# GLA's first factors and keys ahead of the later decays, a spare bank for the third group member, and 26 weight casts on ScalarE

## The chip, the cores and the metric

The kernel runs on one core of a Trainium2 chip. The metric is the device time of one execution in microseconds, lower is better; three executions of the kernel before are given, and one more was profiled.

## What is computed

A sequence of 512 tokens of width 1024 (fp32) passes through four layers: two of a first block and two of a second one. Cut to what matters here:

```python
# first block, twice
h = rms_norm(x, norm1_g) * (1 + sc1) + sh1
ps = token_shift(h @ w_in)                       # r, k, v, decay and gate features
y_a = rwkv7_time_mix(ps, ...)                    # the wkv stage: a chunked delta rule, 8 heads
y_b = multiscale_pool(z_pool, pool_w)
x = x + gt1 * ((gate_a * (y_a @ proj_a) + gate_b * (y_b @ proj_b)) @ w_out)
x = x + gt2 * ((silu(gate) * up) @ w_down)       # gate, up = h2 @ w_gu
# second block, twice
(gq, gk, gv, gg, ra_f, ra_b, aq, ak, av, gate_a, gate_b) = split(rms_norm(h) @ w_in)
la_f, la_b = log_sigmoid(ra @ w_alpha_up + b_alpha) / 16        # both directions
def gla_chunked(q, k, v, log_a):                 # per head (4), chunk of 64 tokens
    cum = cumsum(log_a); last = cum[-1]
    q_dec, k_intra, k_state = q * exp(cum), k * exp(-cum), k * exp(last - cum)
    o = tril(q_dec @ k_intra.T) @ v + q_dec @ state
    state = state * exp(last) + k_state.T @ v
branch_a = (rms_norm(o_f + o_b) * silu(gg)) @ w_o_gla
branch_b = gqa_attention(rope(q), rope(k), v) @ w_o_attn        # 8 heads, 2 of keys
h = h + rms_norm((sigmoid(gate_a) * branch_a + sigmoid(gate_b) * branch_b) @ w_out)
h = h + rms_norm((silu(gate) * up) @ w_ffn_out)                 # gated feed-forward
h = h + rms_norm(sigmoid(h @ w_ple_gate) * (p @ w_ple_proj))
```

## The kernel before

**Projections.** Activations lie transposed, 128 features by 512 tokens in a tile. Every fp32 product is made of three matmuls at the fast type: the weight block's high part by the input's high part (L420, psum<-in_hi,w_hi), by the input's low part (L421), and the weight's low part by the input's high part (L422). A projection of 1024 inputs is 8 such blocks of 128 by 128 into one PSUM bank. Weights come by SyncE's DMA in chunks of four blocks (256 KB, `raw`), in the order in which PE's program asks for them, into a ring of eight slots. POOL makes the high part of each chunk, `w_hi` (L2241, "the cast"), and then the low part, `w_lo` (L2243); only then does PE take it.

**Banks.** `BANKS` (L285) is `{"lin": (0, 1, 2), "bg": (3,), "aux": (4, 5, 6, 7), "lin2": (0, 1), "bg2": (2, 3)}`. `begin` takes the next bank of a pool in turn and waits until the bank's last reader has evicted it. `group` (L466) runs three projections together, block by block in the order of k (L444, L445, L452), since their inputs become ready one by one: wa, GL and GLV at the head of the first block, two fg and one fu ahead of its feed-forward, ra, gq 0 and gk 0 at the head of the second, pg 0 to 2 ahead of its last gate. All three members take banks of "lin".

**Fills.** `side_jobs` holds projections whose results are needed much later (the gates); `fill(n)` (L476) puts the next n blocks of them into PE's program at places where PE would wait, among them `FILL_CORE` (L63) blocks ahead of each GLA head's core. Their matmuls are L485 to L487, 0.228 us apart, so a block is 0.684 us.

**GLA, in `block2`.** For each of four heads h: `gla_in` projects gq, gk (evicted by ACT at L1336), gv token by token (`token_major`, L808 to L810, four blocks, evicted at L1344), and gg (two projections, evicted as sg at L1354). `gla_decay` makes the cumulative decays: PE gz (L834, two matmuls), ACT Abs, Exp, Ln (L1362 to L1369), DVE sums and scan (L1939 to L1962, into la and ln). `gla_factors` on ACT takes exponentials of them (L1380 to L1384). `gla_keys` on DVE multiplies them into qd and kd (L1976, L1979). `gla_core` on PE transposes kd (L846), makes the scores qd by kd (L853), the states gv by kt (L863, L865), a few blocks of fill, and the outputs from sc, gv, qd and gs (L877 to L881); on DVE it masks scores (L1991 to L2000) and runs the states gs (L2011, L2019), makes the next head's keys, and normalises the outputs into go_hi and go_lo (L1592), which the projections p2a read. PE's order is gz 0, gv 0, gz 1, gg 0, gz 2, gq 1, gk 1, gz 3, gv 1, gg 1, then core 0, inputs of head 2, core 1, inputs of head 3, cores 2 and 3, the rest of the fills, p2a. Each engine runs its own program in order.

**The wkv stage** of the first block has four chunks of tokens, with short matmuls between which PE waits for ACT's and DVE's evictions (mt at L1863, gm at L1236); fills stand between them.

The functions that the change touches:

## Time and profile before

| | |
|---|---|
| three executions | 3856.04, 3855.6, 3849.78 us, median 3855.6 |
| the profiled execution | 3852.76 us, its span 3850.8 us |
| mean granted clock of PE | 0.982 |
| busy, share of the span | PE 96% (3707.2 us), DVE 47%, ACT 22%, POOL 59% |
| chain that ended last | PE 86%, DVE 9%, ACT 3%, DMA 1%, issue 1% |

The span is that of one execution on the core. A busy PE does not mean PE at its peak; the time in which PE is not busy is told by its waits. The chain is followed back from the last instruction, at each step to what released it or to the instruction before it on its engine. The granted clock is a share of PE's full speed of 2.4 GHz.

### The profile page before, as it was taken

The numbers are of one execution on the slowest core, as the hardware profiler recorded it, in microseconds if no ns is written. First come the engines' busy times: TensorE is split into PE (matmuls) and PEld (weight loads), VectorE is DVE, ScalarE is ACT, GpSimd is POOL, SyncE is SP. The second block draws the span as 40 slices with busy tenths as digits, with TensorE's granted clock in tenths as the row PEclk, the third lists the DMA queues.
The fourth block names the chain that finished last, engine by engine and source line by source line (L and its number), as shares of the span: only waits on it lengthen the run. The fifth ranks groups of instructions, "written<-read, shape, count | busy, mean of one in ns | idle before, by whom it ended". The sixth has DMA issues, their size and how long they took to land.

```text
span 3850.8 us, 52946 instructions
## 1 busy us (share of the span) xinstructions
PE 3707.2 (96%) x21300; PEld 3007.9 (78%) x21300; DVE 1803.9 (47%) x2338; ACT 851.9 (22%) x1334; POOL 2275.8 (59%) x2222
## 2 busy tenths in 40 slices
PE   5999999999999999999999999999999999999997
PEld 4887778887787678888887678888778876778886
DVE  5654653234744753124453654523464446453335
ACT  3322110004222110003321532000253225220002
POOL 4613777786513777774656356777645553667773
PEclk9999999999999999998999999999989999999999
DMA  5223444342223443332223132333312331323332
GB/s 187 88 84 108 148 142 145 118 147 77 75 84 108 139 147 109 96 99 64 79 80 118 52 104 83 98 96 98 100 52 83 104 94 55 110 82 98 96 97 70
DMA packets 192483, 386.60 MB, mean 100 GB/s; under 512 B 21488, under 2 KB 21616, under 8 KB 190576
## 3 DMA queue, kind: packets, MB, share of 16 engines
q1 hardware_dynamic: 170064, 338.77, 29.2%
q10 hardware_dynamic: 22176, 44.45, 3.3%
q8 instruction: 170, 2.79, 0.3%
q14 instruction: 73, 0.60, 0.1%
HBM read 362.16 MB, written 20.97 MB: 99 GB/s over the span
## 4 chain that ended last, share of the span: by engine, by line
PE 86%; DVE 9%; ACT 3%; DMA 1%; issue 1%; ACTq 0%; SPq 0%; DVEq 0%
PE psum L420 18%; PE psum L422 18%; PE psum L421 18%; PE psum L485 3%; PE psum L487 3%; PE psum L486 3%; PE psum L507 2%; PE psum L444 2%; PE psum L445 2%; PE psum L452 1%; PE psum L975 1%; PE psum L950 1%; PE psum L604 1%; PE psum L592 1%; PE psum L808 1%; PE psum L809 1%
## 5 line engine op out<-in xcount | busy, mean ns | idle before, releaser
L2241 POOL TENSOR_SCALAR w_hi<-raw 128x512 fp32r<-128x512 f32 x1084 | 745.6, 688 | 1434.4 <-DMA raw<-weight_chunks 1430.8
L2243 POOL TENSOR_TENSOR w_lo<-raw,w_hi 128x512 fp32r<-128x512 f32 x1084 | 1494.3, 1379 | 90.4
L420 PE MATMUL psum<-in_hi,w_hi 128*128 128x512 f32 x1920 | 760.4, 396 | 9.4 <-ACT hs L1319 3.1
L421 PE MATMUL psum<-in_lo,w_hi 128*128 128x512 f32 x1920 | 748.2, 390 | 0.0
L422 PE MATMUL psum<-in_hi,w_lo 128*128 128x512 f32 x1920 | 747.8, 389 | 0.0
L420 PEld LDWEIGHTS psum<-in_hi,w_hi 128*128 128x128 f32 x1920 | 360.8, 188 | 97.6 <-issue 11.1
L421 PEld LDWEIGHTS psum<-in_lo,w_hi 128*128 128x128 f32 x1920 | 360.9, 188 | 79.8 <-issue 6.2
L422 PEld LDWEIGHTS psum<-in_hi,w_lo 128*128 128x128 f32 x1920 | 360.8, 188 | 75.4
L485 PE MATMUL psum<-in_hi,w_hi 128*128 128x512 f32 x576 | 253.9, 441 | 1.5 <-ACT sg L1354 1.5
L486 PE MATMUL psum<-in_lo,w_hi 128*128 128x512 f32 x576 | 225.7, 392 | 0.0
L487 PE MATMUL psum<-in_hi,w_lo 128*128 128x512 f32 x576 | 225.6, 392 | 0.0
L1836 DVE TENSOR_TENSOR hs<-hs,psum 128x512 f32<-128x512 f32 x44 | 30.2, 687 | 299.1 <-PE psum L422 281.9
L2173 DVE TENSOR_TENSOR hs<-psum,rs_t 128x512 f32<-128x512 f32 x88 | 60.8, 691 | 220.4 <-PE psum L422 219.7
L1661 DVE SCALAR_TENSOR_TENSOR ada_col<-ada_col,c_act 128x1024 f32<-128x1024 f32 x80 | 114.9, 1437 | 64.1 <-DMA ada_col<-ada_slabs 61.6
L1319 ACT ACTIVATE hs<-psum 128x512 f32<-128x512 f32 x44 | 26.3, 598 | 531.9 <-PE psum L422 531.8
L485 PEld LDWEIGHTS psum<-in_hi,w_hi 128*128 128x128 f32 x576 | 108.5, 188 | 39.0 <-issue 14.8
L1523 ACT ACTIVATE hs<-hs 128x512 f32<-128x512 f32 x44 | 27.8, 633 | 496.4 <-DVE hs L2173 496.4
L444 PE MATMUL psum<-in_hi,w_hi 128*128 128x512 f32 x288 | 122.4, 425 | 15.1 <-ACT in_hi L1066 6.9
L421 PE MATMUL psum<-hid_lo,w_hi 128*128 128x512 f32 x352 | 136.9, 389 | 0.0
L421 PE MATMUL psum<-h_lo,w_hi 128*128 128x512 f32 x352 | 136.9, 389 | 0.0
L420 PE MATMUL psum<-hid_hi,w_hi 128*128 128x512 f32 x352 | 136.9, 389 | 0.0
L422 PE MATMUL psum<-h_hi,w_lo 128*128 128x512 f32 x352 | 136.9, 389 | 0.0
(421 smaller groups left out, 6759.8 us busy)
## 6 DMA issues: line engine op xcount, KB each, us to landing
raw<-weight_chunks SPq DMA_DIRECT2D x1084, 256.0 KB, 2.6
ada_col<-ada_slabs SPq DMA_DIRECT2D x80, 512.0 KB, 4.1
spill<-gate_st ACTq DMA_DIRECT2D x56, 256.0 KB, 2.7
ada_at<-ada_slabs SPq DMA_DIRECT2D x8, 1024.0 KB, 15.6
gin<-spill ACTq DMA_DIRECT2D x32, 256.0 KB, 3.1
mgs<-spill ACTq DMA_DIRECT2D x32, 256.0 KB, 2.7
sml<-small ACTq DMA_DIRECT2D x4, 1024.0 KB, 5.3
spill<-nt ACTq DMA_DIRECT2D x16, 256.0 KB, 2.6
```

The lines of the kernel that those rows point to most:

```text
L420: pe.matmul(bank[:], wh, hi[:, i, :], start=(i == 0), stop=False)
L421: pe.matmul(bank[:], wh, lo[:, i, :], start=False, stop=False)
L422: ins = pe.matmul(bank[:], wl, hi[:, i, :], start=False, stop=(i == len(blocks) - 1))
L444: pe.matmul(banks[n][:], wh, in_hi[:, k, :], start=(k == 0), stop=False)
L445: pe.matmul(banks[n][:], wl, in_hi[:, k, :], start=False, stop=False)
L485: pe.matmul(bank[:], wh, in_hi[:, k, :], start=(k == 0), stop=False)
L486: pe.matmul(bank[:], wh, in_lo[:, k, :], start=False, stop=False)
L487: ins = pe.matmul(bank[:], wl, in_hi[:, k, :], start=False, stop=(k == DT - 1))
L507: ins = pe.matmul(bank[:, t:t + 1], src[:, t * P:(t + 1) * P], kst[:, K_ONES, 0:1], start=(first and t == 0), stop=last, skip_group_check= ...
L1661: ins = stt(buf[:], buf[:], 1.0, c_act[:], ALU.mult, ALU.mult, accum_out=mods[l][:, m:m + 1])
L2241: ts(w_hi[:, slot, :], raw[:, slot, :], 1.0, 1.0, ALU.mult, ALU.mult).then_inc(sem("chunk_hi"), 1)
L2243: ins = tt(w_lo[:, slot, :], raw[:, slot, :], w_hi[:, slot, :].bitcast(F32), ALU.subtract)
```

## The change

1. The third member of a group takes the bank of "bg" (3) rather than one of "lin".
2. Factors of head 0 move on ACT from behind gg of head 1 to directly behind gk of head 1, and keys 0 on DVE from behind decay 3 to behind decay 1. Decay 2 stands on ACT behind the factors, on DVE behind the keys. Decay 3 moves: on PE (gz 3) and ACT behind gv of head 2, on DVE behind core 0. Factors of a head h also wait for the decay of head h + 1.
3. `FILL_CORE` is (4, 4, 4, 14) rather than (5, 2, 2, 15); nine gate projections rather than eight are side jobs of the cores (72 blocks rather than 64, 14 rather than 8 of them behind the last core), and seven rather than eight of attention.
4. In the wkv stages, 13 chunks of weights per layer have their cast w_hi made by ACT, at places between ACT's evictions (`casts_before`), five chunks ahead of the chunk that PE's last finished job has reached; POOL then waits for `cast_ready` and makes w_lo alone.

```diff
+CAST_LEAD = 5
-FILL_CORE = (5, 2, 2, 15)
+FILL_CORE = (4, 4, 4, 14)
...
+        def scalar_casts():
+            return [s for l in range(len(windows_at)) for s in range(wkv_from[l] + CAST_LEAD + 1, windows_at[l])]
...
             def group(members, key):
-                stepped(members, key, ("lin",) * len(members), "lin")
+                stepped(members, key, ("lin", "lin", "bg"), "lin")
...
# PE, block2
-                side_jobs([(("g2a", l, m), "w_in2", l, N_GA + m) for m in range(DT)], "bg2")
+                side_jobs([(("g2a", l, m), "w_in2", l, N_GA + m) for m in range(DT)]
+                          + [(("g2b", l, 0), "w_in2", l, N_GB)], "bg2")
                 gla_in(l, 0, h_in, 0, 1)
                 gla_decay(l, 2)
-                gla_in(l, 1, h_in, 3)
+                gla_in(l, 1, h_in)
                 lane[0] = "lin2"
                 for h in range(GH):
                     gla_core(l, h)
                     if h + 2 < GH:
-                        gla_in(l, h + 2, h_in)
-                fill(DT * DT)
+                        gla_in(l, h + 2, h_in, second=None if h else 3)
+                fill(DT * (DT + 1))
...
-                side_jobs([(("g2b", l, m), "w_in2", l, N_GB + m) for m in range(DT)], "bg2")
+                side_jobs([(("g2b", l, m), "w_in2", l, N_GB + m) for m in range(1, DT)], "bg2")
...
# ACT
+            def casts_before(job):
+                while cast_done[0] < len(casts) and casts[cast_done[0]] < closed_at[job] + CAST_LEAD:
+                    s = casts[cast_done[0]]
+                    slot = slice(s % RING * CHUNK, (s % RING + 1) * CHUNK)
+                    act.wait_ge(sem(f"chunk_in{s % RING}"), 16 * (s // RING + 1))
+                    af(w_hi[:, slot, :], raw[:, slot, :], ACT.Copy).then_inc(sem("cast_ready"), 1)
+                    act.wait_ge(sem("cast_ready"), passed("cast_ready", s))
+                    cast_done[0] += 1
...
-            def gla_in(l, h, first=None, second=None):
+            def gla_in(l, h, first=None, second=None, factors=None):
...
+                if factors is not None:
+                    gla_factors(l, factors)
                 if first is not None:
                     gla_decay(l, first)
...
                     if h:
                         act.wait_ge(sem("qd_ready"), count("qd_ready", (l, h - 1)))
-                    else:
-                        act.wait_ge(sem("cum_ready"), count("cum_ready", (l, GH - 1, 1)))
+                    act.wait_ge(sem("cum_ready"), count("cum_ready", (l, min(h + 1, GH - 1), 1)))
...
                 gla_in(l, 0, 0, 1)
-                gla_decay(l, 2)
-                gla_in(l, 1, 3)
-                gla_factors(l, 0)
+                gla_in(l, 1, 2, factors=0)
                 for h in range(GH):
                     gla_core(l, h)
                     if h + 2 < GH:
-                        gla_in(l, h + 2)
+                        gla_in(l, h + 2, second=None if h else 3)
                 gates_before(("p2a", l, 0), gate_st2)
-                act.wait_ge(sem("gate_out"), count("gate_out", ("g2a", l, DT - 1)))
+                act.wait_ge(sem("gate_out"), count("gate_out", ("g2b", l, 0)))
...
# DVE, block2
-                for h in range(GH):
-                    gla_decay(l, h)
+                gla_decay(l, 0)
+                gla_decay(l, 1)
                 gla_keys(l, 0)
+                gla_decay(l, 2)
                 for h in range(GH):
                     gla_core(l, h)
+                    if h == 0:
+                        gla_decay(l, 3)
...
# POOL
+                if s in casts:
+                    pool.wait_ge(sem("cast_ready"), count("cast_ready", s))
+                else:
+                    pool.wait_ge(sem(f"chunk_in{s % RING}"), 16 * (s // RING + 1))
+                    ins = ts(w_hi[:, slot, :], raw[:, slot, :], 1.0, 1.0, ALU.mult, ALU.mult)
+                    ins.then_inc(sem("chunk_hi"), 1)
+                    pool.wait_ge(sem("chunk_hi"), passed("chunk_hi"))
```

**How the rows move.** The line numbers of the changed kernel are some 8 to 30 higher. On PE, at the end of the first group (wa, GL, GLV) and the projection behind it, before:

```order
L452 MATMUL psum0<-in_lo_51,w_hi_52 128x512
L452 MATMUL psum1<-in_lo_51,w_hi_52 128x512
L452 MATMUL psum2<-in_lo_51,w_hi_52 128x512
L420 MATMUL psum0<-in_hi_50,w_hi_52 128x512
L421 MATMUL psum0<-in_lo_51,w_hi_52 128x512
```

and in the changed kernel:

```order
L460 MATMUL psum0<-in_lo_51,w_hi_52 128x512
L460 MATMUL psum1<-in_lo_51,w_hi_52 128x512
L460 MATMUL psum3<-in_lo_51,w_hi_52 128x512
L428 MATMUL psum2<-in_hi_50,w_hi_52 128x512
L429 MATMUL psum2<-in_lo_51,w_hi_52 128x512
```

The third member has moved from bank 2 to bank 3, and the projection behind the group from bank 0 to bank 2.

On ACT, behind head 1's gk in the first layer, before (ln3 is decay 3, gv1 the values of head 1; factors 0, which write la and dsc0, follow a few rows further down, behind sg1):

```order
L1336 ACTIVATE gk1_146<-psum2 128x512
L1362 ACTIVATE ln30_159<-psum6,col_55 128x512
L1362 ACTIVATE ln31_160<-psum7,col_55 128x512
L1366 ACT_TABLE_LOAD
L1366 ACTIVATE ln30_159<-ln30_159 128x512
L1366 ACTIVATE ln31_160<-ln31_160 128x512
L1369 ACT_TABLE_LOAD
L1369 ACTIVATE ln30_159<-ln30_159,eps_68 128x512
L1369 ACTIVATE ln31_160<-ln31_160,eps_68 128x512
L1344 ACTIVATE gv1_148<-psum0 128x256
L1344 ACTIVATE gv1_148<-psum1 128x256
```

and in the changed kernel, from gk on (the evictions of gv1 follow behind four more rows: the second Exp of decay 2, a load and two Ln):

```order
L1360 ACTIVATE gk1_146<-psum0 128x512
L1405 ACT_TABLE_LOAD
L1405 ACTIVATE la0_151<-ln00_153 128x512
L1407 ACTIVATE ln00_153<-ln00_153 128x512
L1409 ACTIVATE dsc00_174<-dsc00_174 128x3
L1405 ACTIVATE la1_152<-ln01_154 128x512
L1407 ACTIVATE ln01_154<-ln01_154 128x512
L1409 ACTIVATE dsc01_175<-dsc01_175 128x3
L1388 ACTIVATE ln20_157<-psum4,col_55 128x512
L1388 ACTIVATE ln21_158<-psum5,col_55 128x512
L1392 ACTIVATE ln20_157<-ln20_157 128x512
```

Between gk1 and the first gv1, decay 3 has gone, and factors 0 and decay 2 (ln2) have come, with one table load for both of their exponentials.

On DVE, between the outputs of core 0 (go_lo) and the scores of core 1 (sc), before:

```order
L2039 TENSOR_TENSOR ot_173<-ot_173,sg0_149 128x512
L1590 CAST go_hi_140<-ot_173 128x512
L1592 TENSOR_TENSOR go_lo_141<-ot_173,go_hi_140 128x512
L1991 TENSOR_TENSOR sc_167<-psum4,kst_56 128x512
L1997 TENSOR_TENSOR sc2_168<-psum5,kst_56 128x512
```

and in the changed kernel:

```order
L1962 TENSOR_SCALAR la1_152<-psum5,col_55 128x512
L1969 TENSOR_TENSOR la0_151<-la0_151,ln30_159 128x512
L1971 SCALAR_TENSOR_TENSOR la0_151<-keep2_139,la0_151 128x512
L1975 TENSOR_TENSOR ln30_159<-la0_151 128x512
L1987 TENSOR_TENSOR dsc30_180<-ln30_159,la0_151 128x3
L1969 TENSOR_TENSOR la1_152<-la1_152,ln31_160 128x512
L1971 SCALAR_TENSOR_TENSOR la1_152<-keep2_139,la1_152 128x512
L1975 TENSOR_TENSOR ln31_160<-la1_152 128x4x127
L1980 TENSOR_SCALAR ln31_160<-la1_152 128x4
L1982 TENSOR_TENSOR dsc31_181<-la1_152 128x3
L1985 TENSOR_TENSOR dsc31_181<-dsc31_181,la1_152 128x3
L2014 TENSOR_TENSOR sc_167<-psum4,kst_56 128x512
```

The twelve rows of decay 3 (eleven shown, one like the first stands ahead of them) have come between core 0's last output and core 1's first score.

## Rows read from the trace of the kernel before

**Rows 1.** The waits of PE; columns: engine line, waited for; us in total, times, longest.

```profile
PE psum L846 <- DVE kd L1979: 9.2, 2, 4.7
PE psum L579 <- DVE mt L1863: 8.0, 8, 1.5
...
PE psum L420 <- DVE go_lo L1592: 5.3, 2, 2.8
...
PE psum L420 <- ACT hs L1319: 3.1, 2, 1.6
PE psum L420 <- ACT mg L1553: 3.1, 2, 1.6
PE psum L420 <- ACT wa L1145: 2.1, 2, 1.0
...
PE psum L485 <- ACT sg L1354: 1.5, 2, 0.7
...
PE psum L877 <- DVE gs L2019: 0.6, 1, 0.6
```

**Rows 2.** Windows of PE at L846/L853: length, busy (instructions), granted clock, DMA share, GB/s.

```profile
1868.69:1873.69 5.00, 5.00 (x24) 0.52 0.02 3
1922.68:1925.34 2.66, 2.66 (x25) 1.00 0.31 83
2907.16:2911.51 4.35, 4.35 (x24) 0.61 0.00 0
```

**Rows 3.** Windows of ACT: decay 3, then factors 0 (same columns).

```profile
1837.09:1843.89 6.80, 6.64 (x8) 1.00 0.11 35
1860.32:1864.70 4.38, 4.21 (x7) 1.00 0.27 67
```

**Rows 4.** Timeline of ACT: start, duration, line, operation, [idle before <-releaser].

```profile
1836.03 0.60 ACT L1336 ACTIVATE gk<-psum 128x512 f32<-128x512 f32 x1 [3.67 <-PE psum L422]
...
1841.12 1.28 ACT L1369 ACT_TABLE_LOAD   x1
...
1845.91 0.38 ACT L1344 ACTIVATE gv<-psum 128x256 f32<-128x256 f32 x1 [1.18 <-PE psum L810]
...
1910.67 0.39 ACT L1344 ACTIVATE gv<-psum 128x256 f32<-128x256 f32 x1 [2.50 <-PE psum L810]
```

**Rows 5.** Groups of PE from 1833 to 1850 us: the two matmuls of gz 3 (two records each).

```profile
L834 PE MATMUL psum<-ra,sml 16*128 16x512 f32 x4 | 1.1, 640 | 0.0
```

**Rows 6.** Windows: length; busy PE, PEld, DVE, ACT, POOL; clock, DMA share, GB/s.

```profile
1818.88:1830.17 11.29, 11.29 (x50) 8.52 (x49) 10.97 (x10) 8.27 (x10) 10.94 (x9) 1.00 0.29 93
1844.63:1850.80 6.17, 6.17 (x44) 5.79 (x44) 5.86 (x10) 0.87 (x3) 0.00 (x0) 1.00 0.13 42
...
1917.90:1929.20 11.30, 11.30 (x64) 9.88 (x63) 4.10 (x7) 6.31 (x12) 10.88 (x11) 1.00 0.19 58
1924.72:1932.07 7.35, 7.35 (x38) 6.10 (x36) 6.76 (x13) 4.72 (x8) 4.51 (x5) 1.00 0.12 37
```

**Rows 7.** Timeline of DVE: core 1's first instruction.

```profile
1924.72 0.69 DVE L1991 TENSOR_TENSOR sc<-psum,kst 128x512 f32<-128x512 f32 x1 [22.47 <-PE psum L853]
```

**Rows 8.** Timeline of PE: core 1's first output matmul.

```profile
1932.22 0.35 PE L877 MATMUL psum<-sc,gv 128*128 128x128 f32 x1
```

**Rows 9.** Windows around the first projection p2a, layers 0 and 1 (same columns).

```profile
2032.00:2036.00 4.00, 3.25 (x10) 2.67 (x11) 0.60 (x1) 1.91 (x2) 1.95 (x3) 0.74 0.49 144
...
3069.40:3073.40 4.00, 4.00 (x18) 3.33 (x19) 0.69 (x1) 1.92 (x2) 1.91 (x2) 1.00 0.40 136
```

**Rows 10.** Groups of ACT by shape: a copy of the casts' size.

```profile
L1530 ACT ACTIVATE in_hi<-x 128x512 fp32r<-128x512 f32 x16 | 10.1, 632 | 26.0 <-DVE x L2083 25.8
```

**Rows 11.** Timeline of ACT in the wkv stage, first slot of a cast.

```profile
176.13 0.60 ACT L1114 ACTIVATE gate_st<-psum 128x512 f32<-128x512 f32 x1 [0.30 <-PE psum L487]
```

**Rows 12.** Timeline of POOL: its cast of chunk 38.

```profile
163.86 0.62 POOL L2241 TENSOR_SCALAR w_hi<-raw 128x512 fp32r<-128x512 f32 x1 [0.59 <-DMA raw<-weight_chunks]
```

**Rows 13.** The page's DMA issues: KB each, median us from issue to landing.

```profile
raw<-weight_chunks SPq DMA_DIRECT2D x1084, 256.0 KB, 2.6
```

More of the change, by code:

```diff
@@ L288, in emit @@
         windows_at = []
+        wkv_from = []
+        closed_at = {}
+        def scalar_casts():
+            return [s for l in range(len(windows_at)) for s in range(wkv_from[l] + CAST_LEAD + 1, windows_at[l])]
         def ada_in_ffn(l, mm):
@@ L382, in close @@
                 closed[name] = len(closed)
+                closed_at[name] = len(chunks)
                 for s in touched:
@@ L743, in block1 @@
                 fill(FILL_PREP[l])
+                wkv_from.append(len(chunks))
                 for c in range(NCH):
@@ L1104, in _ @@
             stored = [0]
+            casts = scalar_casts()
+            cast_done = [0]
+            def casts_before(job):
[6 more added lines that the diff above has]
+                    cast_done[0] += 1
             def gates_before(job, stage):
+                casts_before(job)
                 while stored[0] < len(side_order) and closed[side_order[stored[0]]] < closed[job]:
@@ L2230, in pool_window @@
                 pool.wait_ge(sem("pooled_ready"), passed("pooled_ready", (l, d)))
+            casts = set(scalar_casts())
             for s in range(len(chunks)):
@@ L2238, in _ @@
                 slot = slice(s % RING * CHUNK, (s % RING + 1) * CHUNK)
-                pool.wait_ge(sem(f"chunk_in{s % RING}"), 16 * (s // RING + 1))
-                ts(w_hi[:, slot, :], raw[:, slot, :], 1.0, 1.0, ALU.mult, ALU.mult).then_inc(sem("chunk_hi"), 1)
-                pool.wait_ge(sem("chunk_hi"), s + 1)
+                if s in casts:
[5 more added lines that the diff above has]
+                    pool.wait_ge(sem("chunk_hi"), passed("chunk_hi"))
                 ins = tt(w_lo[:, slot, :], raw[:, slot, :], w_hi[:, slot, :].bitcast(F32), ALU.subtract)
```

## The prediction

> **What bounds the kernel now.** First the chain that ended last (in the table above): 86% of it is PE, 9% DVE, 3% ACT. PE works 3707.2 of the span's 3850.8 us, so only some 143 us are to be had, wait by wait, and whatever merely moves work between ACT, DVE and POOL counts at nothing unless a PE wait changes. Second, what PE waited for [rows 1], of which I take the waits whose cause the diff touches: qd/kd of GLA's first head (L846 behind DVE, 9.2 us over both layers), the first projection behind a group of three (L420 behind ACT's hs, mg and wa, 3.1 + 3.1 + 2.1), L485 behind sg (1.5), go_lo (5.3), mt in the wkv stage (8.0 in 8), gs (0.6). The 39.1 us of L507 and the 11.7 us behind L1811 are untouched. Third, windows of PE, which show what a wait costs after it is over.
>
> All differences below are against the profiled execution (3852.76 us outside, 3850.8 its span); the median of the three runs, 3855.6, lies 2.8 us above it. A measurement here can tell about 0.2%, 7.7 us, from no change.
>
> **Part 1, factors and keys of head 0 ahead of decays 2 and 3.** Before, ACT makes factors 0 behind gg of head 1, where they end at 1864.70 [rows 3], and DVE's keys follow; PE starts at 1868.69 [rows 2]. After, factors 0 stand directly behind gk of head 1, whose eviction ends at 1836.63 [rows 4]. They take 4.38 us [rows 3], to 1841.0; the keys took 4.0 us from the last factor to PE's start (1864.70 to 1868.69), so the keys stand at about 1845, over 15 us before PE asks. The 9.2 us go whole. Behind the wait the clock was low: the same L846/L853 stretch took 5.00 us at a granted clock of 0.52 and 4.35 at 0.61, and 2.66 at 1.00 [rows 2]: mostly the lower of the clock's two levels, 1.2 GHz, in the first two, and the upper, 2.4, in the last. With no wait I count the last: 2.34 + 1.69 = 4.0 us more. **13.2 us gained** (9.2 if the clock drops for another reason).
>
> **Part 2, what stands in front of the values.** ACT evicts head 1's gv behind that. Before: decay 3, 6.80 us [rows 3]. After: factors 0 and decay 2; the latter needs no load for its exp, since the factors have loaded it: 6.80 - 1.28 (a load, [rows 4]) = 5.52. So 1836.63 + 4.38 + 5.52 = 1846.5, and the first gv is out 0.39 us later, at 1846.9. The fourth gv block needs that first one's bank (three banks, in turn). Before, PE came to it at 1845.91, when the third block was done [rows 4]; after, 1.1 us sooner [rows 5], since the two matmuls of gz 3 have moved behind gv of head 2: 1844.8. That is a new wait of 2.1 to 2.3 us a layer, **4.6 us lost**. Bounds: 0 (ACT comes earlier by a load that is not there, DVE's reads don't matter) and 3.9 a layer (the 2.3 and a clock drop like the 1.6 of go_lo below). By the Trainium skill ("ScalarE: Activation LUTs", What ACT_TABLE_LOAD costs) a switch costs 1283 ns of load and a drain of about 1380 ns; with two switches in the path that wait would be 2.76 us longer in each layer, 5.5 in the sum. The trace shows the load of 1.28 us and the gv evictions directly behind the eight instructions in 6.80 us, 6.64 of it busy, so there is no room for a drain and I take the rows.
>
> **Part 3, decay 3 in front of core 1.** On ACT it stands behind gv of head 2, on DVE between core 0's and core 1's work. gv's last eviction of head 2 starts at 1910.67 [rows 4]; gz 3 follows on PE (1.1 us, [rows 5]), so ACT starts near 1911.5, takes 6.80, and DVE can add the first half from about 1917.9. DVE's part took 11.3 us in decay 1 (first window of [rows 6]), with POOL busy 10.94 of it, and 6.2 in decay 3 (second), with POOL idle; POOL is busy 10.88 us from 1917.9 to 1929.2 (third), so I take 11.3: decay 3 ends at 1929.2. Core 1's DVE chain, which before began at 1924.72, behind 22 idle us [rows 7], takes 7.35 us at most (fourth window), so gs stands near 1936.4. PE started L877 at 1932.22 [rows 8]; it comes 1.1 (gz 3) + 2 x 0.684 (core 1 fills 4 blocks rather than 2) later, 1934.7. **1.8 us a layer, 3.6 lost.** Bounds: 0 (with 6.2 us decay 3 is done at 1924.1, before the chain's old start) and 4.0 a layer (ACT comes 2.2 us later by the wait of part 2). The Trainium skill ("SBUF — State Buffer", Who interferes with whom) says that a DVE instruction with two SBUF inputs and a POOL instruction that reads SBUF exclude each other; the ten DVE instructions here, 5.86 us busy beside an idle POOL and 10.97 beside a busy one, agree.
>
> **Part 4, the spare bank.** The third member of each group moves to bank 3, so the next projection takes bank 2, which nobody holds, rather than bank 0 behind its eviction. Six waits: 3.1 + 3.1 + 2.1 = 8.3 us [rows 1]. Next late is zw, which needs the tanh of wa: its slack is about 1.1 us where 1.04 is taken away; I keep 0.2 for that. **8.1 gained.** Bank rotation behind it also moves L485's first fill off bank 2 behind gg of head 1: it now follows the earlier gg: **1.5 gained** [rows 1].
>
> **Part 5, fills.** Side jobs are conserved: 72 blocks before p2a rather than 64, 56 in attention rather than 64, 0.684 us each. 14 blocks now stand between core 3 and p2a where 8 did: 4.1 us more cover than the 2.8 and 2.5 us of the go_lo waits, **5.3 gained** [rows 1], and 1.6 more, since around the wait of layer 0 the clock was 0.74, while at layer 1 it stayed at 1.00 [rows 9] (eight matmuls 0.43 rather than 0.228 us apart in the first). Core 3 fills 14 rather than 15 blocks ahead of keys: at L877 gs already came 0.6 us late in one layer, and had about 0.3 to spare in the other: 0.68 + 0.35, **1.0 lost**. What attention gives up are the last blocks, behind the last pv, where ao_lo is done some 1.5 us before PE would ask: nothing.
>
> **Part 6, ACT's casts.** 26 of 1084 w_hi casts go from POOL to ACT in the wkv stage: 0.632 us each on ACT [rows 10], 16.4 us in ACT's idle time (it is busy 22%). PE waits for no chunk there, so this gives nothing directly; it spares DVE collisions with POOL ahead of mt, whose waits were 0.8 to 1.5 us: I take the excess of two of them, **1.3 gained**. Bounds: 0, and 3 lost if casts get in front of ACT evictions.
>
> **Sum.** 13.2 + 8.1 + 1.5 + 5.3 + 1.6 + 1.3 = 31.0 gained, 4.6 + 3.6 + 1.0 = 9.2 lost: 21.8 us less, 3831 for the profiled execution, 3834 against the median.
>
> **Rivals.**
> *The new waits are dear.* Both at their upper bounds (7.8 and 8.0) and the low-clock gains half gone: (7.6 + 2.8) about 10 us less gain, near 3844. For it: POOL is busy 10.88 of 11.30 us there [rows 6]. *They are nothing* (ACT or DVE comes earlier): 8.2 more gain, 3826.
> *Decay 3 wholly on the path.* If DVE reaches it only where core 1's scores would start, all 11.3 us stand in front of gs in each layer, 22.6 rather than 3.6: only 2.8 us are left, 3853, no change. It decides if DVE's decay starts after about 1925. Against it: those 22 idle us of DVE [rows 7], and ln ready at about 1918.
> *Slower: ACT waits for a chunk's landing.* ACT's wait for the raw chunk sits in front of evictions that PE needs at once. If the chunk is issued only when ACT comes, each cast costs 2.6 us of landing [rows 13] + 0.63 = 3.2 in gaps that were 0.3 (ahead of 176.13 [rows 11]) to 7.6 us wide. The thirteen gaps fall short of that by 18.4 us a layer, 36.8 in all: 15 slower, 3870. It decides where ACT gets to a cast before the chunk has landed. Against it: POOL began its cast of the first such chunk, landed, at 163.86 [rows 12], 12 us before ACT's slot; the smallest lead of the thirteen is some 8 us.
>
> **How the numbers follow.** Forecast (within its small bounds) 0.60, new waits dear 0.15, nothing 0.08, decay 3 on the path 0.12, landing waits 0.05. The first three are faster by over 0.2%: 0.83; then 0.12 and 0.05. The range 3824 to 3848 takes in the first three and leaves 0.17 out.
>
> **What would show it.** Gone from PE's waits: L846 behind kd, L485 behind sg, L420 behind hs, mg, wa and go_lo. New: one of about 2.2 us in each layer at the token-major matmuls of gv behind ACT's eviction of gv, and one of about 1.8 at core 1's output matmuls behind gs; clock 1.00 in core 0. The rest of the wait list stays within 2 us. Wrong would be a new wait behind rsg, kd of head 1, or ACT evictions in the wkv stage, or the L846 stretch at a low clock without a wait. If the two new waits are over 10 us together, part 3 is where I erred.

## The result

Twenty executions of each, taken in turn: the changed kernel 3847.27 us (3839.48 to 3856.41), the kernel before 3856.26 us (3847.81 to 3863.61); ratio 0.998 with the 95% interval 0.9973 to 0.9987. That is 7.7 us less by the ratio, 5 to 10 by its interval, where 21.8 were forecast: the right sign and about a third of the size; 3847 lies at the upper end of the range. Timed again in another session (12 executions against 31 of the kernel before) the ratio was 0.9968 (0.9957 to 0.998).

The profiled execution of the changed kernel took 3846.49 us, its span 3844.6. From its page, the busy times; PE was busy 3707.2 us before:

```profile
PE 3710.0 (97%) x21300; PEld 3010.2 (78%) x21300; DVE 1803.8 (47%) x2338; ACT 868.3 (23%) x1360; POOL 2247.6 (58%) x2188
```

So PE is idle 134.6 us of the span, 143.6 before. Its waits, columns as in [rows 1] (the lines of the changed kernel are 8 to 31 higher):

```profile
PE psum L428 <- DVE mt L1834: 13.0, 7, 6.0
...
PE psum L587 <- DVE mt L1886: 6.3, 8, 0.8
PE psum L460 <- DVE in_lo L2124: 6.0, 8, 1.1
PE psum L817 <- ACT gv L1370: 5.0, 2, 2.5
PE psum L886 <- DVE gs L2042: 4.9, 5, 1.4
...
PE psum L707 <- ACT wa L1206: 2.1, 2, 1.1
PE psum L726 <- ACT tmp L1183: 1.7, 1, 1.7
...
PE psum L509 <- ACT asq L1439: 1.1, 2, 0.6
PE psum L862 <- DVE ot L2058: 1.0, 1, 1.0
...
PE psum L428 <- DVE ma L2145: 0.9, 1, 0.9
...
PE psum L428 <- ACT gate_st L1138: 0.7, 1, 0.7
...
PE psum L872 <- DVE sc L2014: 0.3, 1, 0.3
```

Against [rows 1]: kd (9.2), go_lo (5.3), hs (3.1), mg (3.1), sg (1.5) and the projection's wait for wa (2.1) are gone, 24.3 us in all, as forecast. What came is the two waits for gv that were forecast (5.0), gs in five places rather than one (4.9 rather than 0.6; the two at core 1 were forecast), and a row of small ones that were not: 2.1 for the tanh of wa, asq 1.1, ot 1.0, ma 0.9, gate_st 0.7. The wait for tmp, 0.6 before, is 1.7.

The same windows of PE as [rows 2], in the changed kernel, and then two more stretches:

```profile
1861.90:1864.56 2.66, 2.66 (x25) 1.00 0.31 99
2898.47:2901.12 2.65, 2.65 (x25) 1.00 0.27 102
2880.00:2885.00 5.00, 4.65 (x26) 0.69 0.00 0
965.00:970.00 5.00, 5.00 (x13) 0.50 0.00 0
```

Head 0's L855/L862 stretch (L846/L853 before) takes 2.66 and 2.65 us at full clock where it took 5.00 and 4.35. But the clock is low in places where it was not in [rows 2]' execution: 0.69 behind the second new gv wait, and 0.50 from 965 to 970 us, in the first block, hundreds of us from anything that the GLA parts touch (though only some 35 us behind the group of wa in the second layer, whose bank has moved). PE's busy time, for the same matmuls, rose by 2.8 us instead of falling by 5.6. How much of that is the change is what the first experiments and a second profile of each kernel had to tell.

On DVE, decay 3's first instruction behind ACT's last logarithm (its two reads of PSUM, L1962, are done earlier, at 1904.13) and its last one, then core 1's first and last ones:

```profile
1909.47 0.79 DVE L1969 TENSOR_TENSOR la<-la,ln 128x512 f32<-128x512 f32 x1 [3.80 <-ACT ln L1395]
...
1920.65 0.16 DVE L1985 TENSOR_TENSOR dsc<-dsc,la 128x3 f32<-128x3 f32 x1
1920.85 0.69 DVE L2014 TENSOR_TENSOR sc<-psum,kst 128x512 f32<-128x512 f32 x1
...
1927.70 0.35 DVE L2042 TENSOR_SCALAR gs<-gs,dsc 128x256 f32<-128x256 f32 x1
```

and on PE the output matmul that waits for them:

```profile
1928.20 0.46 PE L886 MATMUL psum<-sc,gv 128*128 128x128 f32 x2 [1.37 <-DVE gs L2042]
```

From there decay 3 ran 11.3 us (1909.47 to 1920.81) and stood directly in front of core 1's chain of 7.2 us, as in part 3; the wait at its end is 1.37, where 1.8 was forecast.

### The profile page after: what moved, and what is told of

Same layout as the page of the kernel before. It is cut to its first block, busy times and chain, and to the rows that moved or that the text cites. A ratio compares the mean times of both kernels' runs of the same rounds, so it can differ in the third digit from the quotient of the medians.

```text
span 3844.6 us, 52996 instructions
## 1 busy us (share of the span) xinstructions
PE 3710.0 (97%) x21300; PEld 3010.2 (78%) x21300; DVE 1803.8 (47%) x2338; ACT 868.3 (23%) x1360; POOL 2247.6 (58%) x2188
## 4 chain that ended last, share of the span: by engine, by line
PE 85%; DVE 10%; ACT 3%; DMA 1%; issue 1%; ACTq 0%; SPq 0%; DVEq 0%
PE psum L428 18%; PE psum L430 18%; PE psum L429 18%; PE psum L493 3%; PE psum L495 2%; PE psum L494 2%; PE psum L515 2%; PE psum L452 2%; PE psum L453 2%; PE psum L460 2%; PE psum L985 1%; PE psum L960 1%; PE psum L612 1%; PE psum L600 1%; PE psum L619 1%; PE psum L817 1%
## 5 line engine op out<-in xcount | busy, mean ns | idle before, releaser
L2271 POOL TENSOR_SCALAR w_hi<-raw 128x512 fp32r<-128x512 f32 x1054 | 729.0, 692 | 1218.4 <-DMA raw<-weight_chunks 1214.3
L428 PEld LDWEIGHTS psum<-in_hi,w_hi 128*128 128x128 f32 x1920 | 361.8, 188 | 89.1 <-issue 12.6
L430 PE MATMUL psum<-hid_hi,w_lo 128*128 128x512 f32 x352 | 136.9, 389 | 0.0
L428 PE MATMUL psum<-h_hi,w_hi 128*128 128x512 f32 x352 | 136.9, 389 | 0.0
```

The lines of the kernel that those rows point to most:

```text
L428: pe.matmul(bank[:], wh, hi[:, i, :], start=(i == 0), stop=False)
L430: ins = pe.matmul(bank[:], wl, hi[:, i, :], start=False, stop=(i == len(blocks) - 1))
L2271: ins = ts(w_hi[:, slot, :], raw[:, slot, :], 1.0, 1.0, ALU.mult, ALU.mult)
```

## Experiments

Ratios are against the kernel before, timed in turn in the same session; PE idle is the span less PE's busy time on the page of the one profiled execution.

| kernel | ratio (95%) | span | PE busy | PE idle |
|---|---|---|---|---|
| before, first profile | | 3850.8 | 3707.2 | 143.6 |
| before, second (c0_before) | | 3859.0 | 3716.3 | 142.7 |
| changed, first profile | 0.998 (0.9973 to 0.9987) | 3844.6 | 3710.0 | 134.6 |
| changed, second (a0_after) | 0.9968 (0.9957 to 0.998) | 3835.6 | 3704.7 | 130.9 |
| e1_bank | 1.0 (0.9991 to 1.0009) | 3857.5 | 3716.6 | 140.9 |
| e2_order | 1.0001 (0.9991 to 1.001) | 3866.6 | 3718.6 | 148.0 |
| e3_fills | 1.0001 (0.9992 to 1.001) | 3854.8 | 3710.4 | 144.4 |
| e4_casts | 0.9991 (0.9982 to 0.9999) | 3855.4 | 3716.2 | 139.2 |
| v1_values | 0.9949 (0.9931 to 0.9967) | 3845.2 | 3713.7 | 131.5 |
| v2_third | 1.0008 (0.9996 to 1.002) | 3849.2 | 3711.0 | 138.2 |
| v3_both | 1.0014 (1.0 to 1.0027) | 3846.1 | 3714.1 | 132.0 |
| x_wa | 0.9966 (0.9953 to 0.9978) | 3844.1 | 3711.7 | 132.4 |
| x7_states | 0.9962 (0.9949 to 0.9976) | 3835.3 | 3706.8 | 128.5 |
| x8_states | 0.9945 (0.9932 to 0.9957) | 3832.5 | 3705.0 | 127.5 |
| y_core3 | 0.9964 (0.9952 to 0.9977) | 3841.6 | 3713.4 | 128.2 |
| y_rotate | 0.9967 (0.9953 to 0.998) | 3836.5 | 3709.3 | 127.2 |
| y_all | 0.9945 (0.9933 to 0.9957) | 3837.7 | 3710.4 | 127.3 |

**The same kernels once more.** Both are copies without an edit.

> The kernel before itself, profiled once more. If low clock moves about from one execution to the next of the same kernel, PE's busy time differs from 3707.2 by several us while the waits of the GLA stages (L846 9.2, go_lo 5.3, sg 1.5, gs 0.6) repeat to within some tenths; those of L1811 and L2101 may differ by 2 us. If low clock is a fixed consequence of the waits, busy time repeats to within 1 us.

> The changed kernel itself once more, as the measure for its three variants and for how far one profile differs from the next. If the low clock falls in other places from one execution to the next, its PE busy time (3710.0 in the first profile) differs by several us from it while the waits of the GLA stages (gv 5.0, gs some 5, L846 none) stay to within 1 us. If the low clock is a fixed consequence of the waits, busy time and the places of low clock repeat. Ratio to the kernel before 0.998.

PE's row of their pages, the kernel before, then the changed one:

```profile
PE 3716.3 (96%) x21300; PEld 3014.1 (78%) x21300; DVE 1809.8 (47%) x2338; ACT 851.9 (22%) x1334; POOL 2286.4 (59%) x2222
```

```profile
PE 3704.7 (97%) x21300; PEld 3007.3 (78%) x21300; DVE 1795.5 (47%) x2338; ACT 868.2 (23%) x1360; POOL 2251.6 (59%) x2188
```

Two executions of the same kernel differ by 9.1 us of PE busy time (3707.2, 3716.3) with idle times 0.9 apart; of the changed one by 5.3 and 3.7. The second profile of before, at the keys' stretch and at the place near 965 us (windows of PE):

```profile
1875.61:1880.69 5.08, 5.08 (x24) 0.51 0.01 3
2912.19:2917.36 5.17, 5.17 (x25) 0.50 0.00 0
965.00:970.00 5.00, 4.78 (x19) 0.58 0.02 7
```

The low clock behind the keys' wait is there again in both layers (5.08 and 5.17 us rather than 2.66), so that term is real; the low clock near 965 us is there too, without any of the change. In the second profile of the changed kernel it stands some 10 us earlier (0.50 from 955 to 960 us). It is missing only from the first profile of before, which was thus a good execution of its kernel. What the waits do to PE repeats: kd 9.2 and 8.3, go_lo 5.3 and 5.8, gs 0.6 and 0.2 before; gv 5.0 and 5.0, gs 4.9 and 5.6, ot 1.0 and 1.1, ma 0.9 and 0.9, gate_st 0.7 and 0.7 after. Those for the tanh (2.1 and 1.4) and for tmp (1.7 and 0.6) repeat less well.

**One part alone each.** e1_bank is the kernel before with one line:

```diff
-                stepped(members, key, ("lin",) * len(members), "lin")
+                stepped(members, key, ("lin", "lin", "bg"), "lin")
```

> The kernel before with the third group member on bank 3 and nothing else. Theory 1 (the bank's gain is given back in the first block): the four waits behind hs and mg go for good (6.2 us of PE idle less), the two behind wa (2.1) come back as waits of the first zw matmul for the tanh, about 1.1 each; PE idle falls by about 6, and PE's busy time rises by some us in the stretch behind zw (near 107 and 960 us), as in the changed kernel. Ratio about 0.999. Rival (the forecast): 8.1 us less idle, busy time the same, ratio 0.998. A second rival: the later rotation of the banks puts other waits in, idle falls by under 3.

```profile
PE psum L846 <- DVE kd L1979: 11.6, 2, 5.8
...
PE psum L718 <- ACT tmp L1159: 1.9, 1, 1.9
...
PE psum L420 <- DVE ma L2119: 0.9, 1, 0.9
...
PE psum L699 <- ACT wa L1182: 0.7, 2, 0.3
```

The waits for hs and mg went for good (6.2). Those for wa came back as 0.7 for the tanh, and a wait for ma (0.9) is new. The 1.9 for tmp is no mark of the bank: e2_order below has 2.2 with the old banks. The 1.5 in front of the fills (sg) went, and the wait for kd behind them grew by more than that (11.6 rather than 9.2 and 8.3): two waits in a row on one chain, of which the second ends when DVE does. PE idle fell by 1.8 to 2.7 us, which is the second rival.

e2_order is the changed kernel with the old banks, the old fills (the gate projection moved back with them) and no casts on ACT:

```diff
-                stepped(members, key, ("lin", "lin", "bg"), "lin")
+                stepped(members, key, ("lin",) * len(members), "lin")
...
-FILL_CORE = (4, 4, 4, 14)
+FILL_CORE = (5, 2, 2, 15)
...
+            return []
```

> The kernel before with the GLA order alone (factors and keys of head 0 early, decays 2 and 3 late), fills and banks as before, no casts on ScalarE. Theory 1 (DVE is late through all four cores): L846's 9.2 us go, but the gv wait of about 2.5 a layer comes, gs waits of 1 to 3 us at cores 1 to 3 (here there are 2 blocks of fill rather than 4 ahead of cores 1 and 2, so they are longer than in the changed kernel, 6 to 10 us in sum), and PE idle falls by under 3 us. Rival (forecast): idle falls by 9.2 - 4.6 - 3.6 less the 1.4 us a layer that the two fills gave: about 0 at core 1, but nothing at cores 2 and 3. PE busy: the forecast says 4 less; theory 2 (low clock moves rather than goes) says no less than 2 below before.

kd's wait was gone (0 against 9.2), gv's 5.0 there, sc and gs 5.1 together in cores 0 and 1, 2.2 us at core 1 in each layer, none at 2 and 3 (the theory's cores 2 and 3 were wrong). PE idle was 148.0, no less than before: alone, the new order gains nothing.

e3_fills is the kernel before with the fills:

```diff
-FILL_CORE = (5, 2, 2, 15)
+FILL_CORE = (4, 4, 4, 14)
...
-                fill(DT * DT)
+                fill(DT * (DT + 1))
```

(and the gate projection moved with it).

> The kernel before with the fills alone: (4, 4, 4, 14), nine gate projections ahead of p2a. Forecast: go_lo waits go (5.3 us) with 1.6 of low clock, the qd wait grows by 0.68 a layer, core 3's gs wait comes: about 4.5 less in the span, ratio 0.999. Rival, read from the changed kernel: the waits come back as the wait of p2a for its bank (0.7), of the next projection for ma (0.9) and of asq (0.5 to 0.6 a layer), since ACT's loads of the gates now stand behind g2b 0; PE idle falls by only 2 to 3.

```profile
PE psum L846 <- DVE kd L1980: 10.7, 2, 5.4
...
PE psum L877 <- DVE gs L2020: 3.5, 5, 1.0
...
PE psum L501 <- ACT asq L1415: 1.2, 2, 0.6
...
PE psum L853 <- DVE ot L2036: 1.0, 1, 1.0
```

go_lo's waits are gone, and gs has 3.5 us in five places, asq 1.2, ot 1.0, kd 1.5 to 2.4 more. PE idle did not fall at all (144.4). The rival's bank and ma waits did not come with the fills alone.

e4_casts is the kernel before with the casts on ACT.

> The kernel before with 26 casts on ScalarE alone. Forecast: mt waits fall by 1.3 us in all, nothing else: no measurable change. Theory read from the changed kernel: the wkv stages get 1.5 and 2.6 us shorter with mt waits only 1.7 us less, so matmuls there come sooner in other places too, 3 to 4 us in all, ratio 0.999. Rival: ACT comes late to its evictions and new waits behind ACT appear; slower by up to 2 us.

mt's waits in the wkv stages fell to 6.2 us (8.0 and 7.7 before), PE idle to 139.2, ratio 0.9991: the casts do what was forecast and perhaps a little more.

**The new order's two waits.** v1_values:

```diff
-                gla_in(l, 1, 2, factors=0)
+                gla_in(l, 1, second=2, factors=0)
```

> The changed kernel with decay 2 on ACT behind the evictions of head 1's values rather than ahead of them (factors 0 stay ahead). Theory (decay 2 is what the fourth gv block waits for): the two waits of 2.5 us behind ACT's gv go and with them the low clock near 2880 us, 5 to 6 us less than the changed kernel, ratio to the kernel before 0.9965. Rival: the wait moves to core 0 or core 1 (factors 1 wait for decay 2's sums on DVE, and sg comes later), then L846, L855 or L493 waits of 2 us and more appear and the ratio stays at 0.998.

```profile
PE psum L886 <- DVE gs L2042: 8.0, 7, 1.5
...
PE psum L872 <- DVE sc L2014: 1.2, 3, 0.5
```

The gv waits are gone: decay 2 in front of the values was their cause. Of the 5.0 us, gs and sc took 2.7 and 0.9 back (against 5.3 and 0.3, the means of the changed kernel's two profiles), most of it in core 0: 1.5 us a layer rather than 0 to 0.6, where DVE now does decay 2 late. Its ratio is the lower one, 0.9949 against 0.9968 in the same session, but the intervals overlap (0.9931 to 0.9967, 0.9957 to 0.998), so that it is faster is likely and not shown.

v2_third moves decay 3 on PE and ACT:

```diff
+                    if h == 0:
+                        gla_decay(l, 3)
                     if h + 2 < GH:
-                        gla_in(l, h + 2, h_in, second=None if h else 3)
+                        gla_in(l, h + 2, h_in)
```

and v3_both has this and the edit of v1_values.

> The changed kernel with gz 3 on PE and decay 3 on ACT ahead of head 2's gq rather than behind its gv; DVE's order is as it was. Theory (decay 3 reaches DVE too late, by some 8 us, and stands in front of core 1): core 1's gs waits of 1.37 and 1.34 us go, DVE's decay 3 starts before 1900 us; those of cores 0 and 3 stay; 2.7 us less, ratio 0.997. Rival: the gs waits have to do with POOL being busy beside DVE, not with decay 3, and all of them stay.

> Both edits together. If the two waits are apart from each other, 8 us less than the changed kernel, ratio to the kernel before about 0.996; if DVE is full from decay 2 to core 1, decay 2 (now later) and decay 3 (now earlier) meet on DVE, keys 1 come late and a wait of L855 for kd of head 1 takes most of it back.

```profile
PE psum L843 <- DVE ot L2062: 10.6, 2, 5.3
...
PE psum L886 <- DVE gs L2046: 4.2, 6, 0.9
```

Core 1's wait fell from 1.4 to 0.6 us a layer, but gz 3 now asks for a bank of "aux" that core 0's outputs hold until DVE has read them (ot): 5.3 us of wait in each layer, which neither theory had. Both are slower than the changed kernel by 0.4 to 0.5% in the same session, 15 and 18 us, more than the 3.6 to 7.3 us of idle that v2_third's profile has over it (v3_both's has none); both profiles are of the shortest execution. The clock has a part in the rest. Windows of PE behind the two new waits in v2_third, where the changed kernel's profiles show no low clock:

```profile
1877.00:1884.00 7.00, 6.93 (x15) 0.56 0.00 0
2918.00:2925.00 7.00, 7.00 (x15) 0.56 0.01 2
```

That is 3.1 us of lost clock in each layer. The timed executions agree: their mean granted clock is 0.9783 (v2_third) and 0.9773 (v3_both), against 0.9811 for the changed kernel in that session. What such a difference is worth can be estimated from the 17 profiles: PE was busy for 3704.7 to 3710.4 us in those of mean clock 0.982 and for 3716.2 to 3718.6 in those of 0.979, about 3 us for each 0.001, so some 9 and 12 us here. By that estimate some 6 of v3_both's 18 us stay open. So the place of gz 3 behind gv of head 2, which I had priced as 1.1 us of matmul, also spares PE a wait for a bank and the low clock behind it.

**Where the gain on the first group's bank went.** x_wa gives that group its old banks:

```diff
-                stepped(members, key, ("lin", "lin", "bg"), "lin")
+                stepped(members, key, ("lin", "lin", "lin" if key[0] == "n1" else "bg"), "lin")
```

> The changed kernel with the first block's input group (wa, GL, GLV) on its old three banks; the other three groups keep bank 3. Theory (the gain there is given back): the wait of L428 for ACT's wa comes back (2.1), the waits of L707 for the tanh (1.4 to 2.1) go, PE idle is the same as the changed kernel's within 1 us and the ratio to the kernel before stays at 0.997 to 0.998. Rival (forecast: 1.9 of the 2.1 are gained): 1.9 us more idle than in the changed kernel.

As the theory said: 2.1 us for wa, none for the tanh, the same idle time (132.4) and ratio. It showed something more: with the rotation of the banks one step different behind it, gate_st, ma and ot waits of the second block are all 0, and an sg wait of 0.7 is back. With the fills as in the changed kernel, core 3 of the second layer waits 0.3 us in all where it waited 1.9 and 2.0 (ot and gs).

**Where DVE stands in the cores.** x7_states and x8_states are v1_values with

```diff
-FILL_CORE = (4, 4, 4, 14)
+FILL_CORE = (3, 3, 3, 13)
...
-                fill(6)
+                fill(7)
```

and with (2, 2, 2, 12) and fill(8).

> Decay 2 behind the values (the variant that was timed at 0.9949) and one block of fill moved, in each core, from ahead of the keys' wait to between the states' matmuls and the output matmuls (7 rather than 6 there; 3, 3, 3, 13 ahead). Theory (the outputs wait since DVE's scores and states take about as long as PE's six blocks of fill, with 0.2 us to spare, so anything that makes DVE late or PE fast shows there): gs waits of 8.0 fall by 0.68 for each of the seven, to about 3.5; no new wait at L855. 4 to 5 us less than the variant without it, ratio about 0.994. Rival: DVE is late as a whole (decay 3 in front), then the gs waits of core 1 stay and only those of the others shrink, and waits of L855 for keys appear.

> The same with two blocks moved (8 there; 2, 2, 2, 12 ahead). Theory: gs waits 8.0 to under 1, another 2 to 3 us less than with one block, ratio about 0.993. Rival as there; a second one: with 2 blocks ahead of a core, keys are not ready, and L855 waits for kd, or L862 for the bank that DVE's outputs (ot) still hold, grow by as much.

```profile
PE psum L872 <- DVE sc L2014: 5.7, 6, 1.5
...
PE psum L862 <- DVE ot L2058: 2.3, 2, 1.4
PE psum L886 <- DVE gs L2042: 1.8, 2, 0.9
```

gs fell from 8.0 to 4.2 and 1.8, but sc rose from 1.2 to 2.1 and 5.7 and ot from 0 to 0.8 and 2.3: together 9.2, 7.1 and 9.8. One block helps by 2.1 us, the second takes it back. So the theory that PE's six blocks are just too short falls: give them two more and PE waits for DVE a step earlier. DVE as a whole is what ends last in cores 0, 1 and 3. No wait for keys appeared. The three intervals of the ratio overlap.

**Core 3 and p2a.** y_core3 is the changed kernel with `FILL_CORE = (4, 3, 3, 16)`; y_rotate has, ahead of p2a,

```diff
                 lane[0] = "lin"
+                used["lin"] += used["lin"] % 3 == 2
```

and y_all both and the edit of v1_values.

> The changed kernel with fills (4, 3, 3, 16) rather than (4, 4, 4, 14). Theory (core 3's DVE work starts behind core 2's outputs, and two blocks more ahead of core 3 cover them): the waits of core 3 (gs 0.8 to 1.3 in the first layer, ot 1.0 and gs 0.9 in the second) go, 2.7 to 3.2 us; core 1's gs waits grow by up to 0.68 a layer. Net 1.5 to 3 us less PE idle than the changed kernel (134.6 and 130.9 in two profiles). Rival (POOL's work beside DVE decides, wherever the blocks stand): the waits only move to other cores, sum of gs, ot and sc unchanged at 6 to 7.

> The changed kernel, where the second layer's p2a starts one bank on: bank 0 rather than bank 2, on which the last gate still lies. Theory: the wait of L428 for ACT's gate_st (0.7) and that behind DVE's ma (0.9) go, nothing else changes: 1.6 us less idle, not to be told in the ratio (0.997). Rival (ACT's loads of the gates are late since they stand behind g2b 0's store): ma stays or grows.

> Both edits and decay 2 behind the values. If the parts add up: 5 (gv) less 2.4 (gs of core 0) + 1.5 to 3 + 1.6 us less idle than the changed kernel, PE idle about 126, ratio to the kernel before 0.994 to 0.995. If DVE is full, gs, sc and ot together stay near 9 us and the ratio is that of decay 2 behind the values alone (0.995).

y_core3: ot and asq went (2.1 to 2.4 us), but core 3's gs waits are 1.5 in each layer and core 1's 2.3, and gs, sc and ot together 8.1 rather than 6.2 and 7.1. Two blocks more in front of core 3 do not remove its wait, so it was not two blocks too few. DVE there, layer 0, the states' last instructions:

```profile
2005.21 0.42 DVE L2034 TENSOR_TENSOR gs<-gs,psum 128x256 f32<-128x256 f32 x1
2005.67 0.76 DVE L2042 TENSOR_SCALAR gs<-gs,dsc 128x256 f32<-128x256 f32 x1
2006.46 0.42 DVE L2034 TENSOR_TENSOR gs<-gs,psum 128x256 f32<-128x256 f32 x1
2006.92 0.86 DVE L2042 TENSOR_SCALAR gs<-gs,dsc 128x256 f32<-128x256 f32 x1
```

and POOL beside them:

```profile
2005.66 0.62 POOL L2271 TENSOR_SCALAR w_hi<-raw 128x512 fp32r<-128x512 f32 x1 [5.93 <-DMA raw<-weight_chunks]
2006.36 1.26 POOL L2274 TENSOR_TENSOR w_lo<-raw,w_hi 128x512 fp32r<-128x512 f32 x1
```

The same L2042 takes 0.76 and 0.86 us next to POOL's cast and subtraction where it takes 0.35 alone, 0.9 us of the 1.5 in that wait. By the Trainium skill ("SBUF — State Buffer", Who interferes with whom) a tensor_scalar can use the pair of ports that DVE shares with GpSimd, and one of the two then waits for the whole of the other's instruction; the trace agrees, as both of these ended 0.15 to 0.16 us behind the POOL instruction beside them. Moving fills moves the chunks of weights, and with them the moments at which POOL works, so this share is not set by the number of blocks alone. y_rotate: gate_st and ma went, asq stayed, as the theory said (ot went too). y_all: the sum of gs, sc and ot is 10.0 us and the ratio that of v1_values, which is the rival. It and x8_states, at 0.9945, have the lowest ratios here: 13 us less than the changed kernel by its first ratio, 9 by its second, with whose interval theirs just touch (up to 0.9957). No run tells them from v1_values.

## Why the prediction was wrong

Its sum, against the means of two profiles of each kernel, in PE idle time (negative is gained):

| term | forecast | measured |
|---|---|---|
| keys of head 0 (kd) | -9.2 | -8.8 |
| sg | -1.5 | -1.5 |
| groups of hs and mg | -6.2 | -6.3 |
| group of wa | -1.9 | -0.3 |
| go_lo | -5.3 | -5.6 |
| mt in wkv | -1.3 | -1.3 |
| gv | +4.6 | +5.0 |
| core 1 (gs, sc) | +3.6 | +2.8 |
| core 3 (gs, ot) | +1.0 | +2.7 |
| core 0 (gs) | 0 | +0.8 |
| p2a (gate_st, ma) | 0 | +1.6 |
| asq | 0 | +1.2 |
| all PE idle | -16.2 | -10.4 |
| PE busy (clock) | -5.6 | -4.4 (spread 9) |

The rows above the sum make -9.7. The last 0.7 is the balance of waits that no part named: mt at L1811 (11.7 and 13.5 before, 13.0 and 9.7 after), in_lo (5.0 and 4.8, then 6.0 and 6.2), tmp (0.6 and 0.9, then 1.7 and 0.6).

- **Parts 1 and 2 held.** Keys early, 9.2 us gone; a gv wait of 2.50 a layer where 2.1 to 2.3 stood in the sum. The rule in the Trainium skill ("ScalarE: Activation LUTs", What ACT_TABLE_LOAD costs) would, by the prediction's estimate, have made it about 5.1 with a drain at each switch; the measurement decides for the rows, 2.50.
- **Part 3 held** in its chain and nearly in size (decay 3 11.3 us, core 1 waits of 1.37 and 1.61 for 1.8). The rival that has it wholly on the path did not come.
- **Part 4, the step that failed first**: "Next late is zw ...; I keep 0.2 for that". The tanh of wa was next late at once, and 1.8 of the 2.1 came back (x_wa shows that idle and time are the same with and without it). Two things were mis-sized. The slack was 0.7 and not 1.1: of the 22 waits for the tanh in the eleven profiles with the spare bank in this group, 15 are 0.34 us, which is 1.04 less 0.7. The other seven are 0.96 to 1.11, and they are the seven before which DVE's product for wa took 1.73 to 1.89 us rather than 0.75 to 1.08. POOL works beside it in either case; where DVE's instruction stays short, POOL's is the long one (its w_lo 1.78 us in e1_bank, 1.29 in the changed kernel). Kernels with the old bank have the long product too (1.86 in e2_order), but PE comes later there. DVE's product in e1_bank (a wait of 0.34 behind it), then in the changed kernel (1.10):

```profile
73.17 0.75 DVE L1700 SCALAR_TENSOR_TENSOR wa<-zbuf,col,wa 128x512 f32<-128x512 f32 x1 [7.50 <-ACT wa L1145]
```

```profile
73.94 1.88 DVE L1723 SCALAR_TENSOR_TENSOR wa<-zbuf,col,wa 128x512 f32<-128x512 f32 x1 [8.24 <-ACT wa L1169]
```

- **Part 5, the step that cost most**: fills "are conserved", core 3 "1.0 lost", attention "nothing". Moving eight blocks made waits at core 3 (2.7 rather than 1.0) and asq (1.2 rather than 0); e3_fills alone has both, and no gain in idle at all. The waits at p2a (1.6) belong to the rotation of the banks in part 4: that for ma came with e1_bank alone (0.9), that for gate_st (0.7) only with banks and fills together, and x_wa and y_rotate, which turn the rotation by one step, have neither. I priced each move at the wait that it was meant for and at one neighbour, not at the DVE chain and the bank rotation that it displaces.
- **Core 0** was priced at nothing, and gs waits of 0.5 to 0.6 appeared in three of the four layers profiled. The full clock alone does not make them: in y_rotate the stretch in front is at full clock too, and layer 0 has no gs wait. What differs is DVE's sum of the scores, in the changed kernel and then in y_rotate:

```profile
1865.56 1.69 DVE L2023 TENSOR_TENSOR sc<-sc,sc 128x512 f32<-128x512 f32 x1
```

```profile
1861.17 0.69 DVE L2024 TENSOR_TENSOR sc<-sc,sc 128x512 f32<-128x512 f32 x1
```

  POOL works beside both; in y_rotate its w_lo is the long one (1.67 us, 1.28 in the changed kernel). Before the change POOL did nothing at all while DVE worked on core 0; its next chunk came after 10.97 idle us. The likely reason, read from the program and not tested, is that PE had stood still for the keys and so had freed no slot of the ring. Keys in time would then give POOL back its work there, at DVE's cost.
- **The clock term** is the one whose size one cannot settle here. Locally it is right in every profile with and without the early keys: 4.3 to 5.2 us against 2.66. But low clock comes and goes elsewhere by more than that, PE's busy time is 9.1 us apart in two executions of the same kernel, and behind the new wait for gv the clock was low in one layer of the first profile (0.69 from 2880 to 2885 us). Mean against mean, -4.4 with such a spread neither confirms nor refutes -5.6. The timed executions say a little more: in the session of a0_after the mean granted clock was 0.9811 over 12 of the changed kernel and 0.9807 over 31 of the kernel before, which by the estimate above is about 1 us less busy time, give or take 3 for the scatter. That speaks for a good deal less than 5.6. It does not settle it, as the estimate does not hold for every kernel: e1_bank's eleven executions had 0.9777 against 0.9806 and took no longer.
- The terms measured by idle and busy time of the profiles make -14.8, the two timed ratios -7.7 and -12.3. They are not the same measure, as single profiles of before are 8 us apart. With about 1 us for the clock rather than 4.4, idle and clock make some 11.5, near the second ratio. Why the first is 4 to 5 us smaller is open (their intervals overlap).
- **The rival whose number came close**, the new waits dear, near 3844, was not what happened: the two new waits measured 5.0 and 2.8 us, not the 7.8 and 8.0 that it needs. A result near it came from small waits elsewhere and from a clock gain that the timed executions hardly show.

No part by itself has a gain that can be told from none except the casts (e1, e2, e3 at 1.0 to 1.0001, each to 0.1%; e4 at 0.9991), yet together they have one. Two places show why: a part's freed time was held up by a wait that another part removes (sg's 1.5 us went into kd in e1_bank; core 1's 2.2 us a layer in e2_order are 1.4 to 1.6 with the fills). Against the mean of before, PE idle changed by -2.3, +4.9, +1.3 and -4.0 us in e1 to e4, nothing in sum, and by -10.4 with all four parts.

## What to carry to other kernels

When several waits are removed from an engine that is 96% busy, ask for each one which chain arrives next and by how much: a slack read from the trace is a slack to the engine's old time of arrival, and all that is gained upstream is taken from it. Ask too which engine the wait had kept idle beside the next chain: here POOL came back beside DVE at core 0, and one of the two then takes up to 1 us longer. Where one engine (DVE) feeds the same three or four places in a row, moving filler work shifts its wait from one place to the next, and only less work on that engine, or none of another's beside it, shortens it. And profile the kernel before twice before adding a gain from the clock.

## What was not expected of the hardware

The same program, on the same inputs, had PE busy for 3707.2 and 3716.3 us: the granted clock was 1.00 from 965 to 970 us in one execution and 0.58 in the other. The stretch behind the keys' wait, by contrast, was slow in every profile that had the wait (5.00, 5.08, 4.97, 4.34 and 4.73 us in layer 0) and took 2.65 or 2.66 us in every one that had not.
